# Scores of two branches of a hybrid layer as plain fp32 products on halves of the array, instead of three split products each

## What was changed

Queries and keys of mixer A are copied from PSUM once, as plain fp32, by ScalarE, and VectorE makes no low parts of them. Each block of scores is one plain fp32 product for each group, on the row half of the array that holds it, instead of three fp32r products for each. The compressed keys stay block-diagonal over the 128 rows and are also one plain fp32 product instead of three. The semaphores follow. The tables of rotary angles are made once, in both kernels.

```diff
@@ -147,10 +147,10 @@
         w_l = sb("w_l", [P, WB, WIDE])
         xs = sb("xs", [P, NC, OWN])
         gate_raw = sb("gate_raw", [P, NC, NG])
-        kt_h, kt_l = sb("kt_h", [P, 2, S]), sb("kt_l", [P, 2, S])
+        kt_sb = sb("kt_sb", [P, 2, S])
         v_h, v_l = sb("v_h", [P, NT, 2 * P]), sb("v_l", [P, NT, 2 * P])
         stack = sb("stack", [P, 2, 512])
-        qt_h, qt_l = sb("qt_h", [P, 4, OWN]), sb("qt_l", [P, 4, OWN])
+        qt_sb = sb("qt_sb", [P, 4, OWN])
         qbd_h, qbd_l = sb("qbd_h", [P, 4, P]), sb("qbd_l", [P, 4, P])
         z_silu = sb("z_silu", [P, 8, OWN])
         gates, gw = sb("gates", [P, NG]), sb("gw", [P, 3, 2, 2])
...
@@ -161,7 +161,7 @@
         h1vt = sb("h1vt", [P, 2, 2, CP])
         w2k, w2v = sb("w2k", [P, 2, P]), sb("w2v", [P, 2, HD])
         post_k, post_v = sb("post_k", [P, STEPS]), sb("post_v", [P, STEPS])
-        kbd_h, kbd_l = sb("kbd_h", [P, 2 * CP]), sb("kbd_l", [P, 2 * CP])
+        kbd = sb("kbd", [P, 2 * CP])
         vbd = sb("vbd", [P, P])
         cs = sb("cs", [P, 2, 2, CP])
         cden = sb("cden", [P, 3, 4])
...
@@ -360,9 +359,9 @@
                 else:
                     A.activation(r32(ptd_h[:, n - 8, :]), ps[:, weights_bank(n), 0:KEYS], ACT.Copy).then_inc(pt_hi, 1)
-            def k_high(i):
+            def read_keys(i):
                 act.wait_ge(k_tr, i + 1)
-                A.activation(r32(kt_h[:, i, :]), ps[:, 6 - i, :], ACT.Copy).then_inc(k_hi, 1)
+                A.activation(kt_sb[:, i, :], ps[:, 6 - i, :], ACT.Copy).then_inc(kt_read, 1)
             def kb_high(i):
                 act.wait_ge(kb_tr, i + 1)
...
@@ -427,8 +426,8 @@
                     act.wait_ge(zeroed, 2)
                     for g in range(2):
                         rows = slice(HD * g, HD * g + HD)
-                        last = A.activation(r32(kbd_h[rows, CP * g:CP * g + NB]), ps[rows, 2, NB * g:NB * g + NB], ACT.Copy)
-                    last.then_inc(c_hi, 1)
+                        last = A.activation(kbd[rows, CP * g:CP * g + NB], ps[rows, 2, NB * g:NB * g + NB], ACT.Copy)
+                    last.then_inc(kc_read, 1)
                 if p == 10:
                     pt_high(1)
                 if p == 11:
...
@@ -474,11 +473,11 @@
                     read_aux("qa", stack[:, 0, :], ps[:, 4, :], rn[:, 5:6])
                 if p == 4:
                     act.wait_ge(q_tr, 1)
-                    A.activation(r32(qt_h[:, :, :]), ps[:, 6, 0:256].rearrange("p (j s) -> p j s", j=4), ACT.Copy)\
-                        .then_inc(q_hi, 1)
+                    A.activation(qt_sb[:, :, :], ps[:, 6, 0:256].rearrange("p (j s) -> p j s", j=4), ACT.Copy)\
+                        .then_inc(qt_read, 1)
                 if p == 5:
-                    k_high(0)
-                    k_high(1)
+                    read_keys(0)
+                    read_keys(1)
                 if p == 6:
                     act.wait_ge(q_tr, 1)
                     read_aux("zb", stack[:, 0, :], ps[:, 4, :], rh[:, 0:1])
...
@@ -578,10 +577,6 @@
                         last = V.tensor_copy(f[HD * half:HD * half + HD, :, :, g], src[:, half])
                 last.then_inc(f_built, 1)
-            def k_low(i):
-                dve.wait_ge(k_hi, i + 1)
-                V.tensor_tensor(r32(kt_l[:, i, :]), ps[:, 6 - i, :], kt_h[:, i, :], ALU.subtract).then_inc(k_lo, 1)
-
             def kb_low(i):
                 dve.wait_ge(kb_hi, i + 1)
                 V.tensor_tensor(r32(kbt_l[:, i, :]), ps[:, i % 2, 0:KEYS], kbt_h[:, i, :], ALU.subtract).then_inc(kb_lo, 1)
...
@@ -683,12 +678,6 @@
                 if p == 5:
                     block_build(0, 7)
                 if p == 9:
-                    dve.wait_ge(c_hi, 1)
-                    for g in range(2):
-                        rows = slice(HD * g, HD * g + HD)
-                        last = V.tensor_tensor(r32(kbd_l[rows, CP * g:CP * g + NB]), ps[rows, 2, NB * g:NB * g + NB],
-                                               kbd_h[rows, CP * g:CP * g + NB], ALU.subtract)
-                    last.then_inc(c_done, 1)
                     norm(0)
                     mask(2)
                     mask(3)
...
@@ -755,13 +744,6 @@
                             dve.wait_ge(k_rope, t)
                     dve.wait_ge(k_rope, NT)
                     rope_q(0)
-                if p == 4:
-                    dve.wait_ge(q_hi, 1)
-                    V.tensor_tensor(r32(qt_l[:, :, :]), ps[:, 6, 0:256].rearrange("p (j s) -> p j s", j=4), qt_h[:, :, :],
-                                    ALU.subtract).then_inc(q_lo, 1)
-                if p == 5:
-                    k_low(0)
-                    k_low(1)
                     dve.wait_ge(gate_exp, 1)
                     link(V.tensor_scalar(gates[:, :], gates[:, :], 1.0, None, ALU.add))
...
@@ -914,7 +896,7 @@
                     if c == 0 and kind == "v":
                         pe.wait_ge(k_evac, t + 1)
                     if c == 0 and kind == "kb" and t == 0:
-                        pe.wait_ge(k_lo, 2)
+                        pe.wait_ge(kt_read, 2)
                         pe.wait_ge(z_done, 2)
                     if c == 0 and kind == "vb":
                         pe.wait_ge(kb_evac, t + 1)
...
@@ -974,13 +956,10 @@
                 jj, b = m // 2, m % 2
                 if m:
                     pe.wait_ge(s_masked, 2 * m)
-                for q, k in ((qt_h, kt_h), (qt_l, kt_h), (qt_h, kt_l)):
-                    for g in range(2):
-                        rows = slice(HD * g, HD * g + HD)
-                        last = T.matmul(ps[:, g, :], r32(q[rows, 2 * jj:2 * jj + 2, :].rearrange("p j s -> p (j s)")),
-                                        r32(k[rows, b, :]), start=q is qt_h and k is kt_h, stop=k is kt_l)
-                        if k is kt_l:
-                            last.then_inc(s_mm, 1)
+                for g in range(2):
+                    rows = slice(HD * g, HD * g + HD)
+                    T.matmul(ps[:, g, :], qt_sb[rows, 2 * jj:2 * jj + 2, :].rearrange("p j s -> p (j s)"), kt_sb[rows, b, :],
+                             start=True, stop=True).then_inc(s_mm, 1)
             def scores_dilated(i):
                 three(ps[:, i % 2, 0:KEYS], qbd_h[:, i, :], qbd_l[:, i, :], kbt_h[:, i, :], kbt_l[:, i, :], True, True)\
...
@@ -1076,7 +1055,7 @@
                     pe.wait_ge(gate_exp, 1)
                     compressed_transposed(7, k_sb)
                 if (p, s) == (5, 1):
-                    pe.wait_ge(q_lo, 1)
+                    pe.wait_ge(qt_read, 1)
                     keys_transposed(0)
                     keys_transposed(1)
                 if (p, s) == (6, 2):
...
@@ -1085,7 +1064,7 @@
                     fold_heads(7, stack[:, 1, :]).then_inc(z_tr, 1)
                 if (p, s) == (7, 1):
                     pe.wait_ge(aux_read, 3)
-                    pe.wait_ge(k_lo, 1)
+                    pe.wait_ge(kt_read, 1)
                     fold_heads(6, stack[:, 0, :]).then_inc(z_tr, 1)
                 if (p, s) == (8, 1):
                     pe.wait_ge(v_lo, 4)
...
@@ -1104,14 +1083,13 @@
                 if (p, s) == (9, 0):
                     scores(1)
                 if (p, s) == (9, 1):
-                    pe.wait_ge(c_done, 1)
+                    pe.wait_ge(kc_read, 1)
                     pe.wait_ge(f_built, 2)
                     for jj in range(2):
                         qc = slice(2 * jj, 2 * jj + 2)
-                        last = three(ps[:, 3, 2 * CP * jj:2 * CP * (jj + 1)],
-                                     qt_h[:, qc, :].rearrange("p j s -> p (j s)"),
-                                     qt_l[:, qc, :].rearrange("p j s -> p (j s)"), kbd_h[:, :], kbd_l[:, :], True, True)
+                        last = T.matmul(ps[:, 3, 2 * CP * jj:2 * CP * (jj + 1)],
+                                        qt_sb[:, qc, :].rearrange("p j s -> p (j s)"), kbd[:, :], start=True, stop=True)
                     last.then_inc(cs_mm, 1)
                 if (p, s) == (9, 2):
                     transposed(0)
...
```

More of the change, by code:

```diff
@@ L199, in hymba_kernel @@
         gate_mm, gate_exp = sem("gate_mm"), sem("gate_exp")
-        k_tr, k_hi, k_lo = sem("k_tr"), sem("k_hi"), sem("k_lo")
+        k_tr, kt_read, qt_read, kc_read = sem("k_tr"), sem("kt_read"), sem("qt_read"), sem("kc_read")
         kb_tr, kb_hi, kb_lo = sem("kb_tr"), sem("kb_hi"), sem("kb_lo")
@@ L204, in hymba_kernel @@
         h1_tr, h1_tanhed, h1_done = sem("h1_tr"), sem("h1_tanhed"), sem("h1_done")
-        c_mm, c_hi, c_done = sem("c_mm"), sem("c_hi"), sem("c_done")
+        c_mm, c_done = sem("c_mm"), sem("c_done")
         cs_mm, cs_shift, cs_exp, cs_done = sem("cs_mm"), sem("cs_shift"), sem("cs_exp"), sem("cs_done")
@@ L326, in _ @@
             G.memset(h1vt[:, :, :, :], 0.0)
-            G.memset(kbd_h[:, :], 0.0)
-            G.memset(kbd_l[:, :], 0.0).then_inc(zeroed, 1)
+            G.memset(kbd[:, :], 0.0).then_inc(zeroed, 1)
         @block.scalar
@@ L702, in _ @@
```

(6 more changed lines are left out.)

## What the kernel has to compute

```python
h = rmsnorm(x, pre_norm_g)                    # x: 512 x 1024
proj = h @ w_in                               # q_a, k_cmp, v_cmp, k_slc, v_slc, k_win, v_win, gates, z_a, q_b, k_b, v_b, z_b
qa = apply_rope(q_a)                          # 2 groups x 4 heads x 512 x 64
kc = compress_blocks(apply_rope(k_cmp))       # silu(blocks @ w1) @ w2: 31 keys for each group
...
s  = einsum('bgrqd,bgcd->bgrqc', qb, k_cmp) * scale        # compressed branch
s2 = einsum('bgrqd,bgqnld->bgrqnl', qb, ksel) * scale      # selected blocks
s  = einsum('bgrnqd,bgnkd->bgrnqk', q, k) * scale          # window
...
o_a = g[0] * o_cmp + g[1] * o_slc + g[2] * o_win
o_b = dilated_mixture(apply_rope(q_b), apply_rope(k_b), v_b)
mixed = concatenate([o_a * silu(z_a), o_b * silu(z_b)])
x = x + rmsnorm(mixed @ w_out, post_norm_g)
```

## Where the time went without the edit

| what | value |
|---|---|
| time, median of 3 runs | 154.34 us (154.05 to 155.63) |
| the profiled execution's own time | 155.99 us |
| span of its slowest core (core 1) | 153.8 us (others 148.6 to 152.5) |
| TensorE busy (PE) | 138.9 us, 90% |
| VectorE busy (DVE) | 83.6 us, 54% |
| ScalarE busy (ACT) | 67.2 us, 44% |
| chain that ended last, by engine | PE 76%, DMA 12%, ACT 3%, DVE 2% |
| the chain's piece on another engine before TensorE's long stretch | ScalarE's gates, to 48.2 us |
| the next one on another engine | VectorE's sum (m_sum), at 142.7 us |

### Profiler output for the unedited kernel

The page is one execution under the profiler, slowest core; times in us unless marked ns, Lnnn a source line. Parts: engine busy times, 40 slices in busy tenths (PEclk is TensorE's granted clock), DMA queues, the critical chain, the costliest instruction groups (busy, mean ns, idle before and its releaser), DMA issues.

```text
span 153.8 us, 2192 instructions; the slowest of 8 cores (148.6 to 153.8 us)
## 1 busy us (share of the span) xinstructions
PE 138.9 (90%) x828; PEld 107.7 (70%) x828; DVE 83.6 (54%) x212; ACT 67.2 (44%) x131; POOL 1.7 (1%) x11
## 2 busy tenths in 40 slices
PE   7654999999995999999999999999999999999820
PEld 7644999839655686887657487877899888849400
DVE  0337796487204630416189646574969669533182
ACT  3429791671125402227071823536735463550160
POOL 4000000000000000000000000000000000000000
PEclk9999699999999999999999999999999999999996
DMA  4968999979869578686484470751850400040003
GB/s 87 162 252 296 331 332 285 322 199 311 298 210 370 212 279 276 230 305 225 192 237 173 131 253 30 229 180 56 300 193 2 136 0 4 0 128 9 0 0 68
DMA packets 9401, 28.08 MB, mean 183 GB/s; under 512 B 1456, under 2 KB 2224, under 8 KB 9392
## 3 DMA queue, kind: packets, MB, share of 16 engines
q1 hardware_dynamic: 9392, 27.95, 55.9%
HBM read 27.69 MB, written 0.26 MB: 182 GB/s over the span
## 4 chain that ended last, share of the span: by engine, by line
PE 76%; DMA 12%; ACT 3%; SPq 3%; DVE 2%; issue 1%; DVEq 0%
PE ps L932 17%; PE ps L888 17%; PE ps L889 15%; PE ps L890 15%; DMA raw<-in_w_narrow 12%; PE ps L1003 2%; PE ps L980 2%; PE ps L969 2%; ACT w_h L342 1%; SPq L285 1%; PE ps L1007 1%; PE ps L1038 1%; ACT L424 1%; PE ps L1044 1%; PE ps L1059 1%
## 5 line engine op out<-in xcount | busy, mean ns | idle before, releaser
L888 PE MATMUL ps<-w_h,x_h 128*128 128x384 f32 (+1 forms) x112 | 43.4, 387 | 4.8 <-DVE w_l L563 2.0
L889 PE MATMUL ps<-w_h,x_l 128*128 128x384 f32 (+1 forms) x112 | 41.1, 367 | 0.0
L890 PE MATMUL ps<-w_l,x_h 128*128 128x384 f32 (+1 forms) x112 | 41.0, 366 | 0.0
L888 PEld LDWEIGHTS ps<-w_h,x_h 128*128 128x128 f32 x112 | 21.6, 193 | 11.3 <-issue 5.9
L890 PEld LDWEIGHTS ps<-w_l,x_h 128*128 128x128 f32 x112 | 21.7, 194 | 2.0
L889 PEld LDWEIGHTS ps<-w_h,x_l 128*128 128x128 f32 x112 | 21.7, 194 | 1.4
L563 DVE TENSOR_TENSOR w_l<-raw,w_h 128x1024 fp32r<-128x1024 f32 (+2 forms) x16 | 17.0, 1065 | 8.8 <-ACT w_h L342 8.7
L342 ACT ACTIVATE w_h<-raw 128x1024 fp32r<-128x1024 f32 (+2 forms) x16 | 14.9, 932 | 8.7 <-DMA raw<-in_w_narrow 8.7
L932 PE MATMUL ps<-raw,xs 128*64 128x512 f32 x64 | 15.7, 606 | 0.0
L658 DVE SCALAR_TENSOR_TENSOR x_l<-xin,x_h 128x512 fp32r<-128x512 f32 x8 | 5.7, 750 | 8.6 <-ACT x_h L409 8.5
L359 ACT ACTIVATE pt_h<-ps 128x512 fp32r<-128x512 f32 x8 | 4.8, 598 | 12.4 <-PE ps L1003 12.4
(11 more groups left out here) (185 smaller groups left out, 204.7 us busy)
## 6 DMA issues: line engine op xcount, KB each, us to landing
raw<-in_w_wide SPq DMA_DIRECT2D x40, 512.0 KB, 6.1
raw<-in_w_narrow SPq DMA_DIRECT2D x7, 384.0 KB, 9.5
xin<-in_xt SPq DMA_DIRECT2D x2, 512.0 KB, 10.3
xin<-in_xt SPq DMA_DIRECT2D x3, 256.0 KB, 8.6
cst<-in_consts SPq DMA_DIRECT2D x1, 480.0 KB, 7.9
raw<-in_w_narrow SPq DMA_DIRECT2D x2, 192.0 KB, 4.4
xin<-in_xt SPq DMA_DIRECT2D x1, 260.0 KB, 3.6
gpost<-in_post_g SPq DMA_DIRECT2D x1, 256.0 KB, 3.9
```

The costliest lines, as they stand in the source:

```text
L888: T.matmul(dst, r32(lh), r32(rh_), start=first, stop=False)
L889: T.matmul(dst, r32(ll), r32(rh_), start=False, stop=False)
L890: return T.matmul(dst, r32(lh), r32(rl), start=False, stop=last)
```

## Timing with the edit

New time over old: 1.037, so slower.

The changed kernel takes 161.14 us (median of 4 runs, 159.15 to 161.98) against 154.99 us for the kernel before in the same comparison: the ratio is 1.037, 95% interval 1.0303 to 1.0437. It is slower by about 5.7 us (0.037 of 154.99). The prediction said 154.6 us.

The account below looks back on a forecast made before the run. The prediction took TensorE to set the time, so only its own pieces counted: +0.5 us for four score blocks and -0.2 us for compressed scores gave +0.3 us. It forecast 154.6 us, range 153.8 to 156.4 us.

Parts of the forecast that it names:

- which nothing here touches: Ahead of the transposes of line 1044: the one nearby stall, 1.6 us, ends with ScalarE's gates, claimed untouched by the change.
- a second claim: Second half of the projection: VectorE's removed low halves (0.65 us per key, 0.42 us queries) have slack, so pay nothing.
- Row halves do overlap: Score blocks: if row halves overlap as column halves do, each block grows by 0.12 us, four blocks by 0.5 us.
- the term: Score block: two plain fp32 products of 512 columns take 1.01 us, as on column halves, against 0.89 us today.
- The compressed scores: Compressed scores: six products of 0.68 us become two plain ones of 64 columns, about 0.52 us, 0.16 us less.
- The prediction's rival: Score blocks: row halves do not overlap, each up to 1.13 us more, four 4.5 us, 158.8 us; chance about one in eight.

## Looking back

### Why the prediction was wrong

The main cause of the 5.7 us is a wait that the edit moved, not the products that it changed. With two `if` lines gone, VectorE reads ScalarE's gates in period 3 instead of period 5, ahead of the low half of the weights that period 5 uses. TensorE cannot start period 5 without it, and stood still for 4.3 to 5.7 us. With the gates alone put back in period 5 and the plain fp32 scores kept, the kernel took 155.77 us, a ratio of 1.0022 to the kernel before (interval 0.9973 to 1.0071); with the gates alone moved and the scores left as they were, it took 161.23 us, ratio 1.0424 (1.0378 to 1.047). With the gates read early, in period 4, but behind that low half, it took 155.57 us, ratio 1.0019.

**The step that failed: ScalarE's gates, "which nothing here touches".** ScalarE still writes them where it did, but VectorE reads them elsewhere. The prediction took their place in VectorE's order as unchanged and forecast 0.3 us more, from the lengths of TensorE's products. It read the diff as a list of removed and added lines. It counted VectorE's low halves as gone and looked at nothing else in VectorE's order. The lines of the gates carry no mark in the diff, yet the statement above them went away and they fell into another block. With it fell a second claim, that VectorE has slack there, so only TensorE's own pieces count. VectorE did have slack, idle 3.2 to 3.3 us at a time around period 5 of the kernel before, but slack of an engine says nothing about where its waits stand. The Trainium skill has the rule, in PSUM — Partial Sum Buffer, Engine vs sequencer instructions: "ScalarE/VectorE/GpSimdE queues are strict FIFO." The trace agrees: the high half of these weights was there at 36.51 us and the low half did not start until 46.20 us, while VectorE idled 9.24 us for the gates.

**What the stall is made of.** From TensorE's last product of period 4 the chain on ScalarE and VectorE is: copy of the gate path 0.67 us, table load 1.28, exponential 0.28, three steps on the gates 0.18, 0.30 and 0.35, low half 0.96, which is 4.0 us, and with the hand-overs 4.3 us. That is the least stall of any core of the changed kernel, and five of the eight cores show it (4.30 or 4.31 us); on the others the weights' tile that ScalarE splits just before came later, and the stall is up to 5.72 us. Before the change part of the same chain was hidden under twelve products of period 5, 2.2 us long, and the remainder was a stall of 0.2 to 1.6 us ahead of the transposes. On the table load the Trainium skill (ScalarE: Activation LUTs, What ACT_TABLE_LOAD costs) states 1283 ns for the load and about 1380 ns of drain beside it. The trace agrees on the load, 1.28 us; of the drain it shows nothing, as the table load follows the copy by 0.02 us and the exponential follows the load by 0.02 us. The measurement decides: the switch costs 1.3 us here.

**The clock came on top.** On core 2, after an idle stretch of 5.25 us, the granted clock was 0.50 for the twelve products of period 5, the lower of its two levels (1.2 GHz), and they took 4.0 instead of 2.2 us, 1.8 us more. With 17 unused products in the stall the clock there stayed at 1.00, the twelve took 2.2 us, and the kernel took 159.51 us, ratio 1.0286 (interval 1.0242 to 1.0331) against 1.037 (1.0303 to 1.0437) without them. The intervals overlap, so that this part came off the whole time is likely and not shown. The Trainium skill's TensorE: Matmul & The Clock Gate (What's actually happening) says "the default state is throttled, and activity releases the throttle". The traces of core 2 agree, 0.50 after the idle stretch and 1.00 after the filled one; on core 5 the clock fell in spite of the 17 products, after a rest of 2.01 us behind them. Nor did every core of the changed kernel lose this part in full: the twelve products took 4.0 us on four cores and 3.5 to 3.8 us on the other four, where some of them still or again ran at full clock.

**The sum on core 2.** The stall grew from 1.36 to 5.25 us, 3.9 us; the clock cost 1.8 us; the scores and compressed scores 0.5 us. That is 6.2 us. The spans of that core in the two profiled executions differ by 5.2 us. Most of the gap of 1.0 us lies ahead of the stall: this core came to the last twelve products of period 4 at 39.17 us in the kernel after and at 40.04 us in the kernel before, 0.9 us earlier; why is not shown. The times differ by 5.7 us, with an interval of 4.7 to 6.8 us.

**What was right.** Row halves do overlap, and the forecast of +0.3 us was for the products alone. With the gates back in period 5 the kernel took 1.0022 of the kernel before, which is +0.3 us, but the interval, -0.4 to +1.1 us, cannot tell that from the +0.5 us of the rows. A score block of two plain fp32 products of 512 columns takes 1.06 us against 0.89 us for the six fp32r products. The prediction had taken 1.01 us from a pair on column halves, so the term was 0.05 us small for each block: 0.17 us more, 0.7 us for the four blocks, instead of 0.5. The compressed scores take 0.48 us instead of 0.68, 0.2 us less, as predicted. The net is +0.5 us where +0.3 was forecast. The prediction's rival, that row halves do not overlap and each block takes about twice as long, would have put the time at 158.8 us, not far from the measured one. The closeness is chance: a block took 1.06 us, not 2.02.

### What to carry to other kernels

Before costing a diff, write down for each engine the order of its instructions before and after, lines without a mark included: a removed condition moves everything below it. Then ask for every wait in an in-order queue what stands behind it and when it is needed. A 7.7 us wait of VectorE behind one low half cost nothing that the times could show, and a 9.2 us wait ahead of it cost nearly all of the 5.7 us. The long stall of TensorE had a second price here, in the clock, so it was worth more to remove than its length says.

### What the runs showed of the hardware that was not expected

Two plain fp32 products of 64 rows by 128 columns, 512 columns each, take 1.06 us as a pair on row halves, a little more than the 1.01 us of a pair on column halves with 64 stationary columns; a single record lasts 641 ns against 606 ns.

On core 2 the clock was 1.00 after the 1.36 us stall of the kernel before and 0.50 after the 5.25 us of the kernel after. The windows of the kernel before, core 2:

```profile
core 2: us, PE busy (x) PEld busy (x) DVE busy (x) ACT busy (x) POOL busy (x), PEclk, DMA share, GB/s
45.00:46.40 1.40, 0.11 (x1) 0.00 (x0) 0.15 (x1) 1.32 (x2) 0.00 (x0) 1.00 0.88 284
46.40:49.00 2.60, 2.52 (x16) 2.55 (x17) 1.69 (x4) 0.00 (x0) 0.00 (x0) 1.00 1.02 299
```

The length of the last stall does not settle it. With the 17 unused products, core 5 stalled 2.01 us and the clock was 0.62 over its next twelve products; with the gates back in period 5, core 7 stalled 2.14 us and the clock stayed at 1.00. In the kernel after, core 7 stalled 4.31 us and still ran its first three products at full clock before the others went to half. What makes the difference is not shown.
